# One load of the input-projection weights for both prompt tiles, in the second of three passes

### What does this kernel compute?

```python
proj = x @ w_in                        # q, k, v, qi, ki, wi, z, xbc, dt, gates
attn = dsa_attend(rope(q), ..., rope(k), v)
y, conv_new, ssm_new = ssm_branch(xbc, z, dt, ...)   # conv, silu, ssd, norm
mixed = sigmoid(g0 + b0) * (attn @ w_attn_br) + sigmoid(g1 + b1) * (y @ w_ssm_br)
h = layer_norm(ALPHA * x + mixed @ w_out)
s1, s2 = (h @ peer_wq) against keys1, keys2          # top 16 of each, top 16 of the sums
act = gelu(sum(h * peer_u[expert]))                  # 128 rows of u for each token
out = layer_norm(ALPHA * h + sum(gate * act * peer_v[expert]))
```

### What does the change do?

In the second pass both prompt tiles' rows are transposed (xT, other_xT), and each weight tile of conv, q, k, v, z and gates, and dt, is applied to both. ScalarE copies the second tile's results from PSUM to two staging buffers, and the sync queue stores them to a DRAM tensor of 18 x 512 columns. The third pass loads no weights for these and runs no such matmuls; it reads the results back. The ticks get a table for each pass: in the third, conv and qkv places take two and the z and gates places one.

```diff
-TICKS_AT = dict(dt=(0,), z=(1, 0), gates=(1, 0), xbt=(2,), y=(2, 1), late=(2, 1), last=(2,))
+SHARED = CC // 4 + 12
+REST = dict(dt=(0,), late=(2, 1), last=(2,))
+TICKS_AT = (REST, dict(REST, z=(1, 0), gates=(1, 0)), dict(REST, conv=(2,), qkv=(2,)))
...
+        self.works = (1, 2, 0)[n]
...
+        other_xT = stateT[:, 0:D].rearrange("p (k t) -> p k t", k=KC)
+        other_x = stateT[:, D:2 * D]
+        stage = [stateT[:, D + 512 * k:D + 512 * k + 512] for k in range(2)]
...
+            def keep_other(k):                      # sync queue
+
+                if 0 <= k < SHARED:
+                    sp.wait_ge(sb_drained, SR + tile_done(k))
+                    sp.dma_start(kept_tiles[:, 512 * k:512 * k + 512], stage[k % 2]).then_inc(kept_out[k % 2], 16)
...
+                if n == 1:
+                    for k in range(2):
+                        sp.wait_ge(kept_out[k], 16 * (SHARED // 2))
+                    sp.dma_start(GX, kept_tiles[:, 512 * (SHARED - 4):512 * SHARED]).then_inc(gates_back, 16)
                 for j in range(4):
+                    if n == 1 and j == 2:
+                        sp.wait_ge(h_ready, n + 1)
+                        sp.dma_start(passes[2].xraw[:, :, 3:3 + P], kept_tiles[:, 0:512 * CONVS].rearrange("p (c t) -> p c t", c=CC)).then_inc(raw_back, 16)
+                        sp.dma_start(qkv, kept_tiles[:, 512 * CONVS:512 * CONVS + 2048]).then_inc(qkv_back, 16)
                     load(wtile(a["peer_wq"][0], 512 * j), (sb_filled, at["wq"][1] + (1, 2, 5, 6)[j]))
+                if n == 1:
+                    sp.wait_ge(sb_filled, before[n, "end"][1])
+                    sp.dma_start(Z, kept_tiles[:, 512 * (SHARED - 8):512 * (SHARED - 4)]).then_inc(z_back, 16)
...
+            def xs_of(q):                           # TensorE
+                return [xT, other_xT][:q.works]
...
                 for _ in range(4):
-                    product(xT, sf, sbank)
+                    bufs = []
+                    for m, x in enumerate(xs_of(q)):
+                        sf.give(row_tile(sbank(), x, bufs=bufs, free=m == q.works - 1))
                     step("qkv")
...
+            def keep_other(k):                      # ScalarE
+
+                if k >= 2:
+                    act.wait_ge(kept_out[k % 2], 16 * (k // 2))
+                src = bank()
+                sd.give(f(stage[k % 2], src[:, :]))
```

More of the change, by code:

```diff
@@ L112, in __init__ @@
     def __init__(self, tick, limit, places):
-        self.tick, self.limit, self.places, self.n, self.seen = tick, limit, places, 0, []
+        self.tick, self.limit, self.places, self.n, self.seen, self.at_pass = tick, limit, places, 0, [], 0
     def run(self, times):
@@ L121, in at, with tick_places, fill_places @@
     def at(self, place):
-        share = self.places(place)
+        share = self.places(place, self.at_pass)
         self.run(share[self.seen.count(place) % len(share)])
         self.seen.append(place)
-def tick_places(place):
-    return TICKS_AT.get(place, (1,))
-def fill_places(place):
+def tick_places(place, n):
+    return TICKS_AT[n].get(place, (1,))
+def fill_places(place, n):
     return FILL_AT.get(place, (0,))
@@ L205, in build @@
         wbuf = [sb(f"wbuf{i}", HALF * 512)[:, :].rearrange("p (k n) -> p k n", k=HALF) for i in range(4)]
-        small = sb("small", 640)
+        small = sb("small", 672)
         LAY, CARRY, PEER = 18688, 3656, 2 * SLOTS * D
@@ L325, in build @@
         s8 = tiny(8)
-        dtr, dtv, dta, dtu, dtw, av = (tiny(SH) for _ in range(6))
+        dtr0, dtv, dta, dtu, dtw, av, dtr1 = (tiny(SH) for _ in range(7))
         acs, ex = tiny(2 * SH), tiny(3 * SH)
@@ L334, in build @@
         dots, gl, w8 = ([tiny(WB) for _ in range(2)] for _ in range(3))
+        kept_tiles = nc.dram_tensor("second_tile_kept", (P, SHARED * 512), F32, kind="Internal").ap()
         psum = [ctx.enter_context(nc.psum_tensor(f"bank{i}", [P, 512], F32)) for i in range(8)]
@@ L354, in build @@
         gates_ready = sem("gates_ready")
+        kept_out = [sem(f"kept_out{k}") for k in range(2)]
+        raw_back, qkv_back, z_back, gates_back = (sem(f"{s}_back") for s in ("raw", "qkv", "z", "gates"))
         seg_ready, seg_exp, mt_ready = sem("seg_ready"), sem("seg_exp"), sem("mt_ready")
@@ L375, in build @@
         for q in passes:
-            n, s, t = q.n, q.streams, q.t
+            n, s, t, w2 = q.n, q.streams, q.t, q.works
             ssd_v = 1 + G * 4 + G * (t > 0) + G * (t < 2) + 64 * s
             ssd_s = 5 + (33 if s else 4 * (t == 1))
-            for name, v, w in [("x", 0, 2), ("conv", 0, CONVS), ("rows", 3 * q.first, 0), ("dt", 0, 1), ("qkv", 0, 4),
-                               ("z", 0, 8 * (not q.first)), ("tails", 0, 6 * (t != 0)),
+            for name, v, w in [("x", 0, 2 * w2), ("conv", 0, CONVS * w2), ("rows", 3 * q.first, 0), ("dt", 0, w2), ("qkv", 0, 4 * w2),
+                               ("z", 0, 16 * (n == 1)), ("tails", 0, 6 * (t != 0)),
                                ("attention", 3 + KVH * 3, 2 + 5 * s + 3 * KVH), ("ya", 2, 0), ("ssd", ssd_v, ssd_s),
@@ L441, in store_new_rows, with tile_done @@
                     sp.dma_start(dst, qkv[:, o:o + n]).then_inc(kv_out[q.n], 16)
+            def tile_done(k):
+                name, j = ("conv", k) if k < CONVS else ("qkv", k - CONVS) if k < CONVS + 4 else ("z", k - CONVS - 4)
+                return before[1, name][1] + 2 * (j + 1)
+            def keep_other(k):
+                if 0 <= k < SHARED:
+                    sp.wait_ge(sb_drained, SR + tile_done(k))
+                    sp.dma_start(kept_tiles[:, 512 * k:512 * k + 512], stage[k % 2]).then_inc(kept_out[k % 2], 16)
             sp.dma_start(ident, a["table"][:, 0:P]).then_inc(const_in, 16)
@@ L447, in _ @@
                 at = {name: before[n, name] for name in ("conv", "qkv", "z", "ya", "ym", "out", "wq")}
-                for i in range(CONVS):
-                    load(wtile(w_in, O_XBC + 512 * i), (sb_filled, at["conv"][1] + i + 1))
+                for i in range(CONVS if q.works else 0):
+                    load(wtile(w_in, O_XBC + 512 * i), (sb_filled, at["conv"][1] + q.works * (i + 1)))
+                    if n == 1:
+                        keep_other(i - 2)
                     if q.first and i == 1:
@@ L456, in _ @@
                         sp.dma_start(cst[:, P:], a["table"][:, P:]).then_inc(const_in, 16)
-                for j in range(4):
-                    load(wtile(w_in, 512 * j), (sb_filled, at["qkv"][1] + j + 1))
+                for j in range(4 if q.works else 0):
+                    load(wtile(w_in, 512 * j), (sb_filled, at["qkv"][1] + q.works * (j + 1)))
+                    if n == 1:
+                        keep_other(CONVS + j - 2)
                 if q.first:
@@ L465, in _ @@
                     sp.dma_start(q.keys2[:, 1, :], a["peer_keys2"][0]).then_inc(keys_in, 16)
-                for j in range(8):
+                for j in range(8 if q.works else 0):
                     if q.first and j == 2:
@@ L471, in _ @@
                     load(wtile(w_in, O_Z + 512 * j if j < 4 else O_GATE + 512 * (j - 4)),
-                         (fill_done, j + 1) if q.first else (sb_filled, at["z"][1] + j + 1))
+                         (fill_done, j + 1) if q.first else (sb_filled, at["z"][1] + 2 * (j + 1)))
+                    if n == 1:
+                        keep_other(CONVS + 4 + j - 2)
                 for b in range(2):
                     load(wtile(a["w_attn_br"][0], 512 * b), (vb_filled, at["ya"][0] + b + 1))
+                    if n == 1:
+                        keep_other(SHARED - 2 + b)
                 if not q.first:
@@ L506, in _ @@
                     load(wtile(a["w_out"][0], 512 * b), (vb_filled, at["out"][0] + b + 1))
-                if n + 1 < TILES:
+                if n < 2:
                     sp.wait_ge(mixed_ready, 2 * (n + 1))
-                    load_x(passes[n + 1], x1, x_in[n + 1])
+                if n == 0:
+                    load_x(passes[1], x1, x_in[1])
+                    load_x(passes[2], other_x, x_in[2])
+                if n == 1:
+                    for k in range(2):
+                        sp.wait_ge(kept_out[k], 16 * (SHARED // 2))
+                    sp.dma_start(GX, kept_tiles[:, 512 * (SHARED - 4):512 * SHARED]).then_inc(gates_back, 16)
                 for j in range(4):
+                    if n == 1 and j == 2:
+                        sp.wait_ge(h_ready, n + 1)
+                        sp.dma_start(passes[2].xraw[:, :, 3:3 + P], kept_tiles[:, 0:512 * CONVS].rearrange("p (c t) -> p c t", c=CC)).then_inc(raw_back, 16)
+                        sp.dma_start(qkv, kept_tiles[:, 512 * CONVS:512 * CONVS + 2048]).then_inc(qkv_back, 16)
                     load(wtile(a["peer_wq"][0], 512 * j), (sb_filled, at["wq"][1] + (1, 2, 5, 6)[j]))
+                if n == 1:
+                    sp.wait_ge(sb_filled, before[n, "end"][1])
```

(123 more changed lines are left out.)

### What did one profiled run look like?

The page is one execution under the profiler, slowest core; times in us unless marked ns, Lnnn a source line. Parts: engine busy times, 40 slices in busy tenths (PEclk is TensorE's granted clock), DMA queues, the critical chain, the costliest instruction groups (busy, mean ns, idle before and its releaser), DMA issues.

```text
span 1892.5 us, 20822 instructions
## 1 busy us (share of the span) xinstructions
PE 1482.6 (78%) x7541; PEld 705.0 (37%) x7541; DVE 1085.9 (57%) x2812; ACT 457.9 (24%) x1105; POOL 835.7 (44%) x776
## 2 busy tenths in 40 slices
PE   8989897986899767869778998678779765555655
PEld 8544565435633222433346533233433321111111
DVE  3413287047668554772577573764953579954554
ACT  1121422112121433340221114233330222221111
POOL 0000000006432487673445322676653457777774
PEclk9998877998899877889889999788879896778676
DMA  9975454769999899999999999799899969999996
GB/s 298 320 237 173 146 151 142 234 208 355 400 397 388 327 336 374 363 375 372 398 339 400 398 389 355 268 345 402 307 332 355 400 261 382 391 405 404 409 409 267
DMA packets 248789, 625.16 MB, mean 330 GB/s; under 512 B 17748, under 2 KB 55828, under 8 KB 248504
## 3 DMA queue, kind: packets, MB, share of 16 engines
q0 software_dynamic: 110736, 402.88, 56.0%
q1 hardware_dynamic: 137952, 220.96, 33.4%
HBM read 611.55 MB, written 12.23 MB: 330 GB/s over the span
## 4 chain that ended last, share of the span: by engine, by line
PE 43%; DVE 17%; POOL 15%; DMA 15%; issue 6%; ACT 3%; SPq 0%; DVEq 0%; ACTq 0%
PE bank L617 23%; POOL BIG L537 15%; DMA wbuf<-in_w_in_dram 9%; PE bank L574 6%; DMA BIG<-in_peer_v_dram,BIG 6%; PE bank L680 5%; DVE BIG L1355 5%; PE bank L657 2%; ACT BIG L1028 2%; DVE BIG L1597 1%; PE bank L905 1%; DVE BIG L1708 1%; DVE BIG L1613 1%; DVE BIG L1625 1%; PE bank L626 1%
## 5 line engine op out<-in xcount | busy, mean ns | idle before, releaser
L537 POOL DMA_INDIRECT BIG<-in_peer_u_dram,BIG x384 | 426.7, 1111 | 803.6 <-DVEq L1751 459.5
L574 PE MATMUL bank<-BIG 64*64 64x512 f32 x3072 | 500.2, 770 | 245.3 <-DMA BIG<-in_peer_v_dram,BIG 173.0
L617 PE MATMUL bank<-wbuf,BIG 128*128 128x512 f32 x1152 | 521.7, 608 | 19.6 <-DMA wbuf<-in_w_in_dram 15.8
L1355 DVE CUSTOM_DVE_ANT_0 BIG<-BIG 128x1024 f32<-128x1024 f32 x384 | 458.4, 1221 | 91.6 <-DMA BIG<-in_peer_u_dram,BIG 89.6
L537 POOL DMA_INDIRECT BIG<-in_peer_v_dram,BIG x384 | 406.1, 1058 | 229.7 <-PE bank L574 129.1
L617 PEld LDWEIGHTS bank<-wbuf,BIG 128*128 128x128 f32 x1152 | 218.5, 194 | 317.4 <-issue 298.7
L574 PEld LDWEIGHTS bank<-BIG 64*64 64x64 f32 x3072 | 115.1, 158 | 573.0 <-issue 378.9
L1028 ACT ACTIVATE BIG<-bank 128x512 f32<-128x512 f32 (+5 forms) x231 | 117.8, 540 | 638.1 <-PE bank L617 296.2
L1028 ACT ACTIVATE BIG<-cst,small 128x64 f32<-128x64 f32 x384 | 112.0, 339 | 357.7 <-DVE small L1350 357.6
L680 PE MATMUL bank<-BIG,wbuf 128*128 128x128 f32 x1152 | 146.7, 293 | 32.7 <-DMA wbuf<-in_w_in_dram 20.8
L680 PEld LDWEIGHTS bank<-BIG,wbuf 128*128 128x128 f32 x1152 | 143.0, 207 | 42.9 <-issue 16.2
(11 more groups left out here) (161 smaller groups left out, 956.6 us busy)
## 6 DMA issues: line engine op xcount, KB each, us to landing
wbuf<-in_w_in_dram SPq DMA_DIRECT2D x108, 1024.0 KB, 10.2
wbuf<-in_w_ssm_br_dram SPq DMA_DIRECT2D x24, 1024.0 KB, 6.7
wbuf<-in_peer_wq_dram SPq DMA_DIRECT2D x24, 1024.0 KB, 12.9
wbuf<-in_w_attn_br_dram SPq DMA_DIRECT2D x12, 1024.0 KB, 7.8
wbuf<-in_w_out_dram SPq DMA_DIRECT2D x12, 1024.0 KB, 9.9
BIG<-in_state_ssm_dram SPq DMA_DIRECT2D x16, 512.0 KB, 6.6
out_s_ssm_dram<-BIG SPq DMA_DIRECT2D x16, 512.0 KB, 3.7
BIG<-in_peer_u_dram,BIG POOLq DMA_INDIRECT x384, 7.2
```

What stands on the lines that cost most here:

```text
L537: pool.indirect_dma_start(slot, None, table, bass.IndirectOffsetOnAxis(ap=eidx[:, col:col + 1], axis=0)).then_inc(done, 16)
L574: last = mm(acc[i][64 * half:64 * half + 64, :], dg[rows, :], vslot[k][rows, 512 * half:512 * half + 512], start=False, stop=False, skip_g ...
L617: last = mm(dst[:, :], lhs[:, HALF * h + k, :], w[:, k, :], start=(first and h + k == 0), stop=(end and h == 1 and k == HALF - 1))
L1355: nc.vector.tensor_tensor_reduce(uslot[s], uslot[s], H[k // BLOCKS], 1.0, 0.0, ALU.mult, ALU.add, dots[k % 2][:, j:j + 1]).then_inc(dot_do ...
```

### What were the times without the change?

| | |
|---|---|
| median of three runs | 1888.88 us |
| profiled execution, its own time and span | 1894.29 us, 1892.5 us |
| TensorE busy, mean granted clock | 1482.6 us (78%), 0.861 |
| VectorE, ScalarE, GpSimd busy | 1085.9, 457.9, 835.7 us |
| DMA | 625.16 MB, 330 GB/s over the span |
| queue of the gathers, of the other DMA | 402.88 MB, 220.96 MB |
| chain that ended last | PE 43%, DVE 17%, POOL 15%, DMA 15% |

### What was expected?

The prediction took both projection stretches as full on DMA and TensorE, with added matmuls lengthening the second pass: 1889 + 112 - 57 = 1944 us, set to 1940 for hidden work, range 1900 to 1972.

### Did it help?

New time over old: 1.040, so slower.

The kernel became slower: 1967.22 us against 1893.76 us in ten runs of each, a ratio of 1.040 with a 95% interval of 1.0373 to 1.0426.

What follows compares the result with a forecast made beforehand.

Steps and rivals of the forecast that it cites:

- The front of the third pass: Third pass's projections up to its attention: 175 us expected for the 187, with 163 us of VectorE in order.
- The doubled stretch: Second pass's input projections, 443 to 632 us: 140 us more matmuls, some 27 us to give back, growth about 112 us.
- What the saved loads are worth: Third pass's input projections: one load of 18 weight tiles goes away, 38 MB, about 95 us at 397 GB/s.
- The rest of the third pass: The 369 us behind the third pass's projections: some 12 ticks fewer at 3 to 5 us each, 45 us back.
- The rest of the second pass: Second pass behind its input projections, up to the close of its expert sums: no change was forecast.
- The sum: Whole kernel: 1889 + 112 - 57 = 1944 us, set to 1940 because some of the double work would hide.
- The prediction's way to the other side: Third pass at gathers' rate throughout: 420 us for its 556, 136 back against 112, 1865 us; faster by over 1%: 0.09.

### Why was the prediction right, and which terms were off?

The main cause of the slowdown is that the change moves 140 us of matmuls into a stretch where TensorE was already the limit. The projections of the second pass grew from 189.4 to 302.3 us, with TensorE busy for all 302.3 us and the DMA falling from 394 to 265 GB/s. With three quarters of the added matmuls left out, and everything else of the change in place, that stretch took 218.0 us and the kernel 1883.76 us, just under the kernel before (0.9975, interval 0.9953 to 0.9997). Leaving them out took the ratio from 1.040 to 0.9975, about 80 us, more than the 73 us by which the changed kernel had become slower; what is left of the change, with the last quarter of those matmuls, is a gain of 0.25%.

A tick, in what follows, is one of 64 equal parts of a tile's expert work: gathers, two dot products on VectorE and 16 matmul records on TensorE. The front of the third pass is the stretch from the close of the expert sums of the pass before to its own attention.

- **The doubled stretch.** The prediction priced it from the groups of matmuls by line, 140 us of added matmuls less 27 us of waits and low clock: +112 us. Measured +112.9. This term was right, and so was its reason: TensorE had few waits to give back there. Its idle time went from 13.5 us to nothing, its granted clock from 0.96 to 0.99.
- **What the saved loads are worth.** The prediction counted 38 MB of loads, 95 us at 397 GB/s, and a DMA share of 1.03, but gave the stretch that loses them only 12 us back. In the kernel before, with these loads alone left out, the third pass's front fell from 202.1 to 182.7 us and the kernel to 1872.78 us against 1889.28, 0.9925. TensorE still was busy for 175 of those 183 us. A full DMA and a full TensorE stood side by side, and the second one was the limit.
- **The front of the third pass.** It was expected to shrink by 12 us, since VectorE keeps its selection of experts and its FIR (the short convolution) and gets more ticks, 163 us of work in order. It shrank by 23.7, from 202.1 to 178.4. VectorE was busy for 149 us: 21 more dot products came in instead of 24, a tick added 2.7 us of VectorE and not 3.2, and some 5 us of the selection fell outside the stretch. VectorE's order holds only the end of the front: with three of four FIR instructions left out, 25.6 us of VectorE, the front fell by 23.7 us more and the kernel took 1946.91 us (1.0321). Ahead of the FIR the gathers hold it, one tick in some 5 us, with 399 GB/s over the first 112 us (the prediction's 5.4 us for 2.1 MB at 382 GB/s come to 5.5). So taking 87 us of TensorE's busy time out of this stretch, net of the ticks that came in, was worth 24 us.
- **The rest of the third pass.** This is the term that was most wrong: twelve ticks fewer were taken at 3 to 5 us each, 45 us, a price with no row of the trace behind it. Eleven ticks left (756 expert matmul records fell to 580, 16 a tick), and 22.0 us came back, 2 us each. In three other runs with the same code in this stretch it took 332.8 to 338.0 us instead of 338.1, which makes it 2.5 us at most. TensorE's own part of a tick at full clock is 1.95 us. None went from the attention, where ticks wait for gathers (109.4 us before, 109.2 after, with 20.6 and 23.3 us of such waits); those that went stood in the state-space part (118.3 to 111.0), in the products behind it (86.9 to 82.0) and at the end (45.5 to 36.0), where they had cost little but their own work.
- **The rest of the second pass.** The prediction gave it nothing; it grew by 18.5 us, from 349.9 to 368.4. Of these, 8.6 are put down to the round trip through DRAM: the last wq weights queue behind read-backs of 1 MB and more, and TensorE waits for them. With the stores and read-backs cut to one row the stretch took 359.8 us and these waits were gone. With the old tick places at two points of that pass it took 363.1 us, and the next stretch took the 5.3 us back. The remainder, 4.6 us if the two add up, is no more than the same code differs by in this stretch between executions (349.9 and 354.4 us before, 368.4 to 371.9 after), so neither it nor the part of the tick places is settled.
- **The sum.** It stood at 1944 us, and 4 us were taken off because some of the doubled work would hide; none did, as the +112.9 us show. Measured by the windows, 18 us not seen and 23 us hoped for too much stand against 12 us more from the front and 4 us from the tail, which brings 1944 to about 1970. The medians make it 1967 instead of 1940, inside the range of 1900 to 1972 (the 1889 us that the sum starts from is 5 us under the median of ten runs, and the profiled execution after is 8 us over its median). A slowdown of 51 us was forecast and 73 measured. That the sign and the largest term came out is the mechanism; that the errors of the other terms partly cancelled is luck.

The prediction's way to the other side was that the third pass would run at the gathers' rate throughout and take 420 us. It took 516.5 us (178.4 + 338.1). The gathers' rate held for the first 112 us of it; then came VectorE's order at the end of the front, and in the 338.1 us behind it the DMA moved only 290 GB/s. What holds those 338.1 us was not tested.

Could the gathers have used the DMA that the doubled stretch leaves idle? With 24 ticks there instead of 12, the stretch cost 24 us more, the rest of the pass 34 us less and the next stretch 7 us more; the kernel took 1960.8 us, 1.0397 of before, which can't be told from the change as it was. Every tick brings its own matmuls to the engine that is full.

The Trainium skill, in "Perfetto Trace Analysis", section "Optimization Strategy", says that where the most contended engine changes over time, interleaving those regimes may help as well as improving each one. The run with 24 ticks in the doubled stretch agrees only so far as the two stretches together became 10 us shorter; no gain of the whole kernel is shown.

### What carries over to other kernels?

When a load is shared by computing two tiles at once, price the matmuls in the place to which they go and the place that they leave apart from each other: 113 us were added where TensorE was 93% busy, and 24 came back where it had been 90% busy, because VectorE and the gathers, with the ticks moved there, had nearly as much to do. A DMA share of 1.0 did not say here that bytes were the limit; taking the loads away alone, with the matmuls running on stale weights, measures what they are worth before the restructuring is built. Background work that is spread over the program costs what its place charges: 2 to 2.5 us for each tick that left the rest of the third pass here, not the 3 to 5 us of the forecast.

### What was not expected of the hardware?

- The DMA held 400 GB/s over the 154.7 us of the third pass's front with three of its four FIR instructions left out, and 394 GB/s over the second pass's projections before. The Trainium skill, in "DMA: Bandwidth & Descriptors", section "Where 436 GB/s comes from", puts the binding limit between HBM and SBUF at about 358 GB/s per core beside a fabric ceiling of 435. These stretches lie above the first and below the second, and the measurement decides for a program that runs on one core; no run here has a second core moving data beside it.
- The same 16 expert matmul records took 1.95 us in the doubled stretch, where the granted clock was 0.99. In the third pass's front, where nearly every tick follows 1.0 to 8.9 us of idle time, they took 1.95 to 3.7 us, 3.1 on the mean, at a mean granted clock of 0.71: one of 2.21 us ran at 1.00, one of 3.69 us at 0.50 (2.4 and 1.2 GHz). So a tick that stands alone can cost TensorE nearly twice what it costs between matmuls. Whether that lengthened this stretch was not tested; TensorE was idle for 83 of its 178 us.
